# S5 output products in 64x64 quarters of TensorE, reading the scan's own memory

## What was changed

The states stay in `xs`; `sp`, its zeros and its copies are gone. `xs` now holds direction before part, and the backward direction stands in order of time, so that the scan walks down in it as it walks up in the forward one. A product takes one group of a pair: 64 states (a half of the array's rows) by 64 chunks (a half of its columns), read from `xs` with a stride of 64 elements. The pairs of a block alternate between two PSUM banks, and odd pairs put their groups in the other half of the columns, so that four successive products lie in four quarters. The Gelu of a block is two instructions, one a bank. Its table load is issued before the first block. The two modulation steps, after blocks 0 and 1 until now, stand ahead of blocks 0 and 1 in VectorE's order. The order of channels is adapted in the weights on the host.

```diff
@@ GpSimd
-            nc.gpsimd.memset(xs[:, 0, :, :, :], 0.0).then_inc(x_zero, 1)
-            g.wait_ge(x_zero, 1)
-            for b in range(2):
-                g.wait_ge(r_mm, 6 + 2 * b)
-                for d in range(2):
-                    for h in range(2):
-                        nc.gpsimd.memset(sp[d][b][64 * h:64 * h + 64, :, :, 1 - h, :].rearrange("p r k n -> p (r k) n"), 0.0).then_inc(sp_zero, 1)
-            g.wait_ge(sp_zero, 8)
+            for d in range(2):
+                nc.gpsimd.memset(xs[:, NCH * d, d, :, :], 0.0).then_inc(x_zero, 1)
+            g.wait_ge(x_zero, 2)
             g.wait_ge(r_ev, PAIRS)
+            row = 4 * PAIRS
+            def state(m, r, parts):
+                first, last = (xs[:, b:b + 1, d, r:r + 1, 0:1].offset for b, d in ((m, 0), (NCH - m, 1)))
+                return bass.AP(xs, first, [[(NCH + 1) * row, P], [last - first, 2], *parts])
             def scan_steps(first, last):
+                whole, swapped = [[1, 2 * PAIRS]], [[PAIRS, 2], [1, PAIRS]]
                 for m in range(first, last):
...
-                    nc.gpsimd.tensor_tensor(new, new, scan[:, 1, ::-1, :], ALU.add).then_inc(sc_add, 1)
+                    new = state(m + 1, 0, swapped)
+                    nc.gpsimd.tensor_tensor(new, new, scan[:, 1, :, ::-1, :], ALU.add).then_inc(sc_add, 1)
...
-            for q in range(4):
-                wait_pos(g, o_mm, q - 1)
-                ks = slice(4 * q, 4 * q + 4)
-                for d in range(2):
-                    for h in range(2):
-                        rows = slice(64 * h, 64 * h + 64)
-                        before = xs[rows, 0:NCH, 0, d, ks]
-                        nc.gpsimd.tensor_copy(sp[q % 2][d][rows, 0, :, h, :],
-                                              (before[:, ::-1, :] if d else before).rearrange("p m k -> p k m")).then_inc(sp_ready, 1)
@@ ScalarE (states(0) to states(3), the same copies of the imaginary part, are gone)
             def outputs(q):
                 a.wait_ge(o_mm, q + 1)
                 wait_pos(a, y_tr, q - 1)
-                nc.scalar.activation(yn[q % 2][:, :, :, :].rearrange("n i k c -> n k i c"),
-                                     bank[S5_BANK[q]].rearrange("n (k i c) -> n k i c", i=STEPS, c=CH), ACT.Gelu_apprx_tanh).then_inc(o_ev, 1)
+                for b in range(2):
+                    nc.scalar.activation(yn[q % 2][:, :, b::2, :].rearrange("n i k c -> n k i c"),
+                                         s5_bank[q][b][:, 0:2 * P].rearrange("n (k i c) -> n k i c", i=STEPS, c=CH), ACT.Gelu_apprx_tanh).then_inc(o_ev, 1)
...
-            states(1)
+            preload(ACT.Gelu_apprx_tanh)
@@ VectorE
-                            part = src[:, :, d, :, ::-1] if d else src[:, :, d, :, :]
-                            nc.vector.tensor_copy(xs[:, 1:1 + NCH, :, d, k0:k0 + 2].rearrange("p m r k -> p k r m"), part).then_inc(r_ev, 1)
+                            nc.vector.tensor_copy(xs[:, 1 - d:1 - d + NCH, d, :, k0:k0 + 2].rearrange("p m r k -> p k r m"), src[:, :, d, :, :]).then_inc(r_ev, 1)
...
             for q in range(4):
-                if 1 <= q < 3:
-                    mix_step(q - 1)
+                if q < 2:
+                    mix_step(q)
@@ TensorE
+        s5_bank = ((bank[2], bank[3]), (pa, pb), (bank[0], bank[1]), (bank[2], bank[3]))
             def outputs(q):
-                pe.wait_ge(sp_zero, 4 * min(q + 1, 2))
-                pe.wait_ge(sp_ready, 4 * q + 4)
-                pe.wait_ge(sp_i_ready, 4 * q + 4)
+                pe.wait_ge(sc_add, 2 * (NCH - 1))
                 pe.wait_ge(t_in, 16 * 8 * (q + 1))
-                if q < 2:
+                if q == 0:
                     pe.wait_ge(k_ev, 4)
+                elif q == 1:
+                    pe.wait_ge(a_k, TILES)
+                elif q == 2:
+                    pe.wait_ge(yb_lo, HEADS // 2)
                 else:
-                    pe.wait_ge(yb_lo, HEADS // 2)
-                for k in range(4):
-                    o = bank[S5_BANK[q]][:, P * k:P * k + P]
+                    pe.wait_ge(o_ev, 2)
+                def region(k, h):
+                    c = h ^ (k & 1)
+                    return s5_bank[q][k & 1][64 * c:64 * c + 64, P * (k // 2):P * (k // 2) + P]
+                for kk in range(0, 4, 2):
                     for d in range(2):
                         for r in range(2):
-                            mm(o, sp[q % 2][d][:, r, k, :, :].rearrange("p h n -> p (h n)"),
-                               cp[q][d][r][:, k, 1 - d:1 - d + STEPS, :].rearrange("p j c -> p (j c)"),
-                               start=(d == 0 and r == 0), stop=False, skip_group_check=True)
-                    for h in range(2):
-                        ins = mm(o[64 * h:64 * h + 64, :], uc[:, 8 * q + 2 * k + h, :], tm[q][:, h, k, :],
-                                 start=False, stop=True, skip_group_check=True)
+                            for k in range(kk, kk + 2):
+                                for h in range(2):
+                                    rows = slice(64 * h, 64 * h + 64)
+                                    state = xs[rows, d:d + NCH, d, r, 4 * q + k]
+                                    mm(region(k, h), state, cp[q][d][r][rows, k, 1 - d:1 - d + STEPS, :].rearrange("p j c -> p (j c)"),
+                                       start=(d == 0 and r == 0), stop=False, skip_group_check=True)
+                    for k in range(kk, kk + 2):
+                        for h in range(2):
+                            ins = mm(region(k, h), uc[:, 8 * q + 2 * k + h, :], tm[q][:, h, k, :], start=False, stop=True, skip_group_check=True)
                 ins.then_inc(o_mm, 1)
```

More of the change, by code:

```diff
@@ L123, in build @@
         step = sb("step", [P, 2, 2, 2, PAIRS])
-        stepA, stepB = step[:, 0, :, :, :], step[:, 1, :, :, :]
+        stepA, stepB = (step[:, i, :, :, :].rearrange("p d r k -> p r d k") for i in range(2))
         ddiag = sb("ddiag", [2 * CH, PAIRS, CH])
@@ L177, in build @@
         bbd = [at(f"bbd{q}", kb, [P, 2, 2, 4, 2 * CH]) for q, kb in enumerate((22, 48, 50, 14))]
-        scan = at("scan", 139.75, [P, 2, 2, 2 * PAIRS])
+        scan = at("scan", 139.75, [P, 2, 2, 2, PAIRS])
         kf = at("kf", 72, [P, 15 * CH])
@@ L185, in build @@
         ctmp = [w[:, 4:, :].rearrange("p k c -> p (k c)")[:, 0:4 * (STEPS + 1) * CH].rearrange("p (k j c) -> p k j c", k=4, c=CH) for w in w_raw]
-        sp = [[at(f"sp{b}{d}", 105.25 + 4 * b + 8 * d, [P, 2, 4, 2, NCH]) for d in range(2)] for b in range(2)]
         yn = [at(f"yn{b}", 52 + 2 * b, [P, STEPS, 4, CH]) for b in range(2)]
@@ L282, in build @@
         u_tr = sem("u_tr"); u_ev = sem("u_ev"); rs_done = sem("rs_done"); rt_tr = sem("rt_tr"); rt_ev = sem("rt_ev")
-        sp_zero = sem("sp_zero"); r_mm = sem("r_mm"); r_ev = sem("r_ev"); x_zero = sem("x_zero"); sc_mul = sem("sc_mul"); sc_add = sem("sc_add")
-        cp_done = sem("cp_done"); bbd_ready = sem("bbd_ready"); k_mm = sem("k_mm"); k_ev = sem("k_ev"); sp_ready = sem("sp_ready"); sp_i_ready = sem("sp_i_ready")
+        r_mm = sem("r_mm"); r_ev = sem("r_ev"); x_zero = sem("x_zero"); sc_mul = sem("sc_mul"); sc_add = sem("sc_add")
+        cp_done = sem("cp_done"); bbd_ready = sem("bbd_ready"); k_mm = sem("k_mm"); k_ev = sem("k_ev")
         o_mm = sem("o_mm"); o_ev = sem("o_ev"); y_tr = sem("y_tr"); y_ev = sem("y_ev"); ya_h = sem("ya_h"); ya_l = sem("ya_l")
@@ L339, in build @@
         SPREAD_AT = C_OUT - 4
-        S5_BANK = (2, 3, 0, 1)
+        s5_bank = ((bank[2], bank[3]), (pa, pb), (bank[0], bank[1]), (bank[2], bank[3]))
         CP_AT = (0, 0, 0, 0, 0, 0, 4, 8, 10, 12, 13, 17, 18, 22, 22, 24, 24)
@@ L610, in _ @@
+            g.wait_ge(x_zero, 2)
             g.wait_ge(r_ev, PAIRS)
-            def flat(ap):
-                return ap.rearrange("p r d k -> p r (d k)")
+            row = 4 * PAIRS
+            def state(m, r, parts):
+                first, last = (xs[:, b:b + 1, d, r:r + 1, 0:1].offset for b, d in ((m, 0), (NCH - m, 1)))
+                return bass.AP(xs, first, [[(NCH + 1) * row, P], [last - first, 2], *parts])
             def scan_steps(first, last):
+                whole, swapped = [[1, 2 * PAIRS]], [[PAIRS, 2], [1, PAIRS]]
@@ L614, in scan_steps @@
                 for m in range(first, last):
-                    prev, new = flat(xs[:, m, :, :, :]), flat(xs[:, m + 1, :, :, :])
-                    nc.gpsimd.tensor_tensor(scan[:, :, :, :], prev.unsqueeze(1).broadcast_to([P, 2, 2, 2 * PAIRS]),
-                                            step[:, :, :, :, :].rearrange("p a r d k -> p a r (d k)"), ALU.mult).then_inc(sc_mul, 1)
+                    nc.gpsimd.tensor_tensor(scan[:, :, :, :, :].rearrange("p a d r k -> p a d (r k)"),
+                                            state(m, 0, whole).unsqueeze(1).broadcast_to([P, 2, 2, 2 * PAIRS]),
+                                            step[:, :, :, :, :].rearrange("p a d r k -> p a d (r k)"), ALU.mult).then_inc(sc_mul, 1)
```

(19 more changed lines are left out.)

## What the kernel has to compute

```python
def one_sequence(us):                       # us: tokens x 32 groups x 16 channels
    y = jnp.zeros(us.shape, jnp.float32)
    for (a_re, a_im, bb_re, bb_im), rev in ((fwd, False), (bwd, True)):
        bu_re = jnp.einsum("tgc,gpc->tgp", us, bb_re)      # p: 64 states of a group
        bu_im = jnp.einsum("tgc,gpc->tgp", us, bb_im)
        ...
        _, _, s_re, s_im = lax.associative_scan(_diag_linear_op, (a_re_t, a_im_t, bu_re, bu_im), reverse=rev, axis=0)
        y = y + jnp.einsum("tgp,gcp->tgc", s_re, cr) - jnp.einsum("tgp,gcp->tgc", s_im, ci)
    return y
y = lax.map(one_sequence, ug)
y = y + ug * d_skip.astype(jnp.float32).reshape(S5_GROUPS, S5_GROUP)
y = jax.nn.gelu(y.reshape(Bsz, T, D_A))
y = y * jax.nn.sigmoid(y @ w_glu.astype(jnp.float32) + b_glu.astype(jnp.float32))
```

## The kernel as it stood

| | before |
|---|---|
| times, us | 898.51, 900.46, 976.04 |
| median, us | 900.46 |
| profiled execution: its own time, us | 897.16 |
| profiled execution: span of its slowest core, us | 895.4 |
| spans of the 8 cores, us | 888.4 to 895.4 |
| mean granted TensorE clock of the cores | 0.983 to 0.992 |
| PE busy | 853.3 us, 95% |
| DVE busy | 542.0 us, 61% |
| ACT busy | 322.1 us, 36% |
| POOL busy | 197.2 us, 22% |
| share of PE in the chain that ended last | 86% |
| `ada_w<-in_ada_w`, 1024 KB, issue to landing | 6.1 us (median of 40) |

### Profiler output for the unedited kernel

The page is one execution under the profiler, slowest core; times in us unless marked ns, Lnnn a source line. Parts: engine busy times, 40 slices in busy tenths (PEclk is TensorE's granted clock), DMA queues, the critical chain, the costliest instruction groups (busy, mean ns, idle before and its releaser), DMA issues.

```text
span 895.4 us, 17410 instructions; the slowest of 8 cores (888.4 to 895.4 us)
## 1 busy us (share of the span) xinstructions
PE 853.3 (95%) x7248; PEld 712.9 (80%) x7248; DVE 542.0 (61%) x1004; ACT 322.1 (36%) x540; POOL 197.2 (22%) x337
## 2 busy tenths in 40 slices
PE   4899999889999979999999999999999999989998
PEld 3677877556777867888888888888888899988998
DVE  1789758697166857877777747777763222344520
ACT  4366334477735226433341124444432211220000
POOL 4800078888400222111110001111111400000000
PEclk9799999999998998999999999999999999999999
DMA  9953322466324743555564544555543594989940
GB/s 284 321 142 100 113 86 68 130 151 156 118 79 137 242 145 131 188 211 212 212 238 170 226 164 142 188 188 188 206 140 115 194 285 144 328 268 318 325 152 21
DMA packets 44670, 161.76 MB, mean 181 GB/s; under 512 B 6160, under 2 KB 10672, under 8 KB 38192
## 3 DMA queue, kind: packets, MB, share of 16 engines
q1 hardware_dynamic: 44400, 160.05, 54.2%
q10 hardware_dynamic: 192, 0.61, 0.2%
HBM read 158.11 MB, written 0.43 MB: 177 GB/s over the span
## 4 chain that ended last, share of the span: by engine, by line
PE 86%; DVE 6%; DMA 3%; issue 3%; ACT 2%; SPq 0%; DVEq 0%; ACTq 0%
PE pj L1422 50%; PE pj L1409 8%; PE pa L1409 4%; PE pb L1409 4%; PE pj L1440 3%; PE pj L1731 2%; DMA ada_w<-in_ada_w 2%; PE pn L1645 2%; PE pj L1820 1%; PE pb L1447 1%; DVE w_lo L976 1%; DVE ada_acc L987 1%; DMA xT<-in_x 1%; PE pn L1592 1%; PE pj L1657 1%
## 5 line engine op out<-in xcount | busy, mean ns | idle before, releaser
L672 ACT ACTIVATE w_hi<-w_raw 128x1024 fp32r<-128x1024 f32 (+2 forms) x88 | 96.5, 1098 | 266.1 <-PE pj L1422 259.3
L1422 PE MATMUL pj<-h_hi,w_hi 128*128 128x512 f32 x448 | 177.6, 396 | 1.2 <-ACT gpad L913 1.2
L1422 PE MATMUL pj<-h_hi,w_lo 128*128 128x512 f32 x448 | 174.7, 390 | 0.0
L1422 PE MATMUL pj<-h_lo,w_hi 128*128 128x512 f32 x448 | 174.5, 389 | 0.0
L976 DVE TENSOR_TENSOR w_lo<-w_raw,w_hi 128x1024 fp32r<-128x1024 f32 (+2 forms) x88 | 112.8, 1283 | 87.3 <-ACT w_hi L672 87.0
L987 DVE SCALAR_TENSOR_TENSOR ada_acc<-ada_w,cond,ada_acc 128x256 f32<-128x256 f32 x216 | 111.2, 582 | 0.0
L1422 PEld LDWEIGHTS pj<-h_hi,w_hi 128*128 128x128 f32 x448 | 84.2, 188 | 22.3 <-issue 4.1
L1422 PEld LDWEIGHTS pj<-h_hi,w_lo 128*128 128x128 f32 x448 | 84.1, 188 | 18.3
L1422 PEld LDWEIGHTS pj<-h_lo,w_hi 128*128 128x128 f32 x448 | 84.2, 188 | 16.7
L646 POOL TENSOR_TENSOR hid_lo<-hidf,hid_hi 128x512 fp32r<-128x512 f32 x22 | 29.0, 1320 | 284.6 <-ACT hid_hi L918 284.6
L1422 PE MATMUL pj<-hid_hi,w_hi 128*128 128x512 f32 x176 | 70.2, 399 | 0.0
(11 more groups left out here) (328 smaller groups left out, 1481.1 us busy)
## 6 DMA issues: line engine op xcount, KB each, us to landing
ada_w<-in_ada_w SPq DMA_DIRECT2D x40, 1024.0 KB, 6.1
w_raw<-in_ffn_w_gate SPq DMA_DIRECT2D x24, 512.0 KB, 3.5
w_raw<-in_ffn_w_up SPq DMA_DIRECT2D x24, 512.0 KB, 3.9
w_raw<-in_ffn_w_down SPq DMA_DIRECT2D x16, 704.0 KB, 4.1
ring<-in_ffn_w_gate SPq DMA_DIRECT2D x17, 512.0 KB, 7.9
ring<-in_ffn_w_up SPq DMA_DIRECT2D x17, 512.0 KB, 8.5
ada<-in_ada_w SPq DMA_DIRECT2D x8, 1024.0 KB, 24.1
w_raw<-in_ab_w_in SPq DMA_DIRECT2D x16, 512.0 KB, 4.1
```

The costliest lines, as they stand in the source:

```text
L672: nc.scalar.activation(w_hi[u][:, 0:k, :], w_raw[u][:, 0:k, :], ACT.Copy).then_inc(w_hi_ready, 1)
L1422: ins = mm(acc[u], w[u][:, j, :], x(j), start=(i == 0 and p == 0), stop=(i == k - 1 and p == 2))
```

## Expected

TensorE sets the pace before; afterwards VectorE's list (17.9 us from the landing at 243) bounds the gating start, 5.8 us earlier, about 1 us taken back by the clock: 899.5 to 894.7 us, 8 in 10 between 890 and 899.5.

## Timing with the edit

The kernel now needs 0.72% less time.

The changed kernel is faster: the ratio of its time to that of before is 0.9928, with a 95% interval of 0.9906 to 0.9951. On the undisturbed time of before, 899.5 us, that is 6.5 us less (4.4 to 8.5). The median of all executions, 935.95 us against 900.66, says something else, since in most of the changed kernel's executions one die ran at a lower clock; the ratio leaves those executions out.

The account below looks back on a forecast made before the run.

Parts of the forecast that it names:

- TensorE's part gets some 12.5 us shorter: TensorE's output products: state passes about 8.3 us instead of 18.5, table products about 4.5 instead of 7.0.
- priced at 32 ns by the chunk states' passes: State products on TensorE: 256 quarter passes at 32 ns each, about 8.3 us instead of 18.5.
- the 70 ns of the forecast: Table products on TensorE, alternating over four regions: about 4.5 us instead of 7.0.
- Most of that is not kept; VectorE's list from the landing sets the start: Before the gating products: VectorE has 17.9 us of modulation steps, channel blocks and weight splits after the weight blocks land.
- The blocks land some 6.1 us later, at 243: Modulation weight blocks, loads issued at 236.7 us after the attention: they land some 6.1 us later, at 243.
- That is 5.8 us earlier: VectorE's split of the last channel block, before the gating products: at about 261 us, 5.8 us earlier than before.
- A longer stretch at the lower clock may take back about 1 us: Products after TensorE's idling: at the lower clock they take 0.63 us instead of 0.40, costing about 1 us.
- The way to the other side, strided weights: States read as weights at 256-byte stride: at 109 ns a pass, 28 us instead of 18.5, time 906 us.

## Looking back

### Why the prediction was right, and which of its steps were off

The changed kernel takes 0.9928 of the time of before, 6.5 us less (4.4 to 8.5); 4.8 us less were forecast, and the direction and the range held. So did the main reason, that VectorE's list of work keeps most of TensorE's gain from arriving. What held the kernel before, though, the prediction had only in part.

**Main cause.** The gain is made between the attention and the gating products. Before, two limits stood within 1.4 us of each other there: TensorE's last output product (behind it the Gelu, a rounding of weights and two channel blocks), and VectorE's list of work, whose first block waited for ScalarE's copies of the states. The change moves both. With fewer products alone, in the old kernel, the stretch from VectorE's last attention split to its last split of the S5 outputs went from 24.9 to 23.5 us; with fewer copies alone it stayed at 24.9; the change, which does both, has 21.9 on average, and 21.1 with the modulation steps left in their old order. Another 2.5 us come ahead of it: the first output block takes 3.84 us of TensorE's timeline instead of 5.70, and TensorE no longer waits 0.68 us for ScalarE's first copies (done at 232.7 us, the product starts at 232.9). This part is read from the traces, and no run takes it apart. The last 0.7 us lie in the gating products (below). Two smaller parts of the change, the Gelu in two halves and its table load issued early, were not tried alone. In the trace they are off the path: on core 0 the first Gelu is over at 238.6 us and TensorE turns that block round at 240.5, so a table load of 1.28 us in its old place would still be done in time.

**"TensorE's part gets some 12.5 us shorter."** Missed in size: the output blocks take 15.8 us of TensorE's time where they took 23.4, 7.6 us less. A pass in a 64x64 quarter was priced at 32 ns by the chunk states' passes. Inside a run of them four start every 145 ns or so, 36 ns each, but half a block has only 32 such passes before 8 passes of another shape, and the 32 take 1.38 us from first start to the next shape's start, 43 ns each; the 8 take 0.59 us, 74 ns each, close to the 70 ns of the forecast. The Trainium skill (TensorEngine Tiling (Array Packing), Key Properties) says that different tiles can load weights and multiply in parallel: the trace agrees, with records of 316 ns on average starting every 36 ns. The same section says that changing the tiling mode drains TensorE; the trace has about 0.2 us more per run of 32 than 32 times 36 ns, which fits, though no run shows that this is the reason. The miss cost nothing, since TensorE was no longer what the gating waited for: with 96 of the 256 passes left out of the changed kernel, the last split stayed where it was.

**"Most of that is not kept; VectorE's list from the landing sets the start."** Right. The list was forecast at 17.9 us and is 18.1. With the wait for the landing taken away the last split came 2.1 us earlier than on the cores with an early landing. The Trainium skill (TensorEngine Tiling (Array Packing), PSUM Bottleneck) warns that after a fourfold gain of TensorE the copies out of PSUM may become the bottleneck. Here that came at a smaller gain (15.8 us instead of 23.4) and only as a part of VectorE's list, which also has splits and modulation: TensorE is idle for 3.3 us between 251 and 257 us on the slowest core.

**"The blocks land some 6.1 us later, at 243."** Right on average only: from the issue to the step that uses the block it is 5.8 us over the eight cores, but 7.2 on the slowest core and 5.2 on core 0. On five cores the block lands 3.6 to 3.8 us after the last attention split, just when block 0 is ready, on three 1 to 3 us later. Since the change puts the first modulation step ahead of block 0, the late ones push the whole list: the stretch to the last S5 split is 22.2 to 23.9 us against 21.0 to 21.3. With the old order kept, all eight cores had 20.9 to 21.2. So the move of the two steps gives nothing in this stretch and costs 0.8 us there on average; 0.5 of them came back in the gating products, where the three late cores found the clock back at 2.4 GHz. In the old kernel the move did nothing either (24.9 us).

**"That is 5.8 us earlier."** Right in size: the last S5 split comes 2.5 us earlier by the stretch up to the last attention split and 3.0 by the one behind it, 5.5 us. The way there was incomplete. The prediction subtracted two points in time and so got the waits of before into the sum without naming them. It took TensorE alone for what set the pace, and did not see that block 0 waited for ScalarE's copies, nor that the weights of the gating wait behind the last Gelu.

**"A longer stretch at the lower clock may take back about 1 us."** Wrong in sign: the part from the last S5 split to the last split of the gated outputs became 0.7 us shorter. The clock does fall, but on half of the cores while TensorE waits anyway. The slowest core in three stretches:

```profile
251.00:257.00 6.00, 2.70 (x58) 2.25 (x52) 5.23 (x12) 1.46 (x5) 0.00 (x0) 0.91 0.02 5
257.00:263.00 6.00, 5.90 (x41) 4.39 (x41) 4.27 (x6) 2.08 (x4) 0.00 (x0) 0.52 0.38 120
263.00:270.00 7.00, 6.53 (x31) 5.44 (x32) 3.27 (x6) 4.34 (x6) 0.00 (x0) 1.00 0.92 345
```

(Columns: stretch, length, busy us and count of PE, PEld, DVE, ACT, POOL, then clock, DMA share, GB/s.) TensorE is busy for 2.70 of 6 us, then its granted clock is 0.52 from 257 to 263 us, nearly all of it at the lower level (1.2 GHz), and it is back at 2.4 GHz when the last block is split, at 263.4. On cores 2, 3 and 6 it came back later and this part takes 17.9 us; on cores 1, 4 and 7 it is 15.3 or 15.4. The mean went from 17.3 to 16.6. Nothing in the prediction told which cores would be which, so this term, 1.7 us off, is most of why the gain came out larger than forecast, and that is luck.

**The way to the other side, strided weights.** That states read with a stride of 256 bytes cost 109 ns a pass did not come true. A strided load of a quarter has a longer record than a packed one (245 against 135 ns, medians), but such loads overlap, and a pass starts every 36 ns, or 43 with the change of shape. The Trainium skill (SBUF — State Buffer, Door 1: The DMA port swizzle, the note on cachelines) has each access that goes to a new 16-byte line pay a penalty, and 256 bytes apart each one does; the longer record agrees. No run has the same passes with packed states, so whether the stride takes a part of the 36 ns is not shown.

**Left open.** The changed kernel with 96 quarter passes left out was 5.2 us faster than the change in its mean core span (881.8 against 887.0), of which the part between the last attention split and the gated outputs explains 1.4; and the one with the modulation steps in their old order 2.8, of which it explains 0.3. The rest lies in parts where the instructions are the same. It was measured on another occasion than the change, and there the kernel before was shorter too (shortest execution 895.78 us against 898.09), so it may belong to the occasion and not to the kernels. By mean core spans the change itself gains 4.7 us in the profiled executions (891.4 to 886.7), less than the 6.5 of the ratio and the 6.3 of the parts between the marks.

### What to carry to other kernels

Before pricing a faster stage, follow the last start behind it back through every engine: here two chains ended within 1.4 us of each other, one through TensorE and one through ScalarE's copies and VectorE, and shortening one alone gave 1.4 us or nothing, both together 3.0. The chain through TensorE also passed a rounding of weights that stood behind the last Gelu only by ScalarE's order; to put it ahead was not tried. Once TensorE is ahead, the next limit is the list of the engine that empties PSUM, so put nothing in front of that list that waits for a transfer; work already on the critical list should come first, and the load-bound step behind it.

### What the runs showed of the hardware

- Four 64x64 quarters, visited in turn, start four f32 passes of 128 columns every 145 ns or so, 36 ns each, and each record is some 316 ns long; a run of 32 takes 1.38 us until a pass of another shape starts. In the kernel before, a run of 8 passes of the full array took 1.09 us, 136 ns each.
- Weights read with a stride of 256 bytes load in 245 ns a quarter, packed ones in 135 ns; the passes with the strided ones started every 36 ns.
- A drop to half clock is not always a cost: in the profiled execution of the change it cost 2.5 us where it reached into the gating products (17.9 us), and nothing that shows where it fell into a wait (15.4 us).
